# Output projection with routing: residual add on GpSimd, router's logits by column halves and a fold, another order on VectorE

**Profile.** The page is one execution under the profiler, slowest core; times in us unless marked ns, Lnnn a source line. Parts: engine busy times, 40 slices in busy tenths (PEclk is TensorE's granted clock), DMA queues, the critical chain, the costliest instruction groups (busy, mean ns, idle before and its releaser), DMA issues. The chain is left out here.

```text
span 2186.9 us, 40449 instructions
## 1 busy us (share of the span) xinstructions
PE 1983.7 (91%) x13272; PEld 1590.7 (73%) x13273; DVE 1582.0 (72%) x3149; ACT 1050.6 (48%) x2056; POOL 533.8 (24%) x571
## 2 busy tenths in 40 slices
PE   6999999998999987689999399999899998999976
PEld 3788888886787776378888278788687876778732
DVE  3558888986988888389998568664547674648757
ACT  2312111112888887144453267555436564647623
POOL 1013444430111153015654301001110101010055
PEclk8999999998999999789999599999999999999989
DMA  8686555665667577767777289975758797769978
GB/s 258 236 294 233 210 184 189 228 223 173 201 196 260 183 263 255 251 198 246 257 262 245 81 301 396 347 287 180 253 198 297 278 350 266 259 247 381 398 243 312
DMA packets 221315, 553.21 MB, mean 253 GB/s; under 512 B 28802, under 2 KB 43482, under 8 KB 219929
## 3 DMA queue, kind: packets, MB, share of 16 engines
q1 hardware_dynamic: 170891, 425.60, 55.6%
q0 software_dynamic: 25088, 75.71, 9.7%
q10 hardware_dynamic: 25239, 50.67, 6.7%
HBM read 456.95 MB, written 167.56 MB: 286 GB/s over the span
## 5 line engine op out<-in xcount | busy, mean ns | idle before, releaser
L2530 DVE TENSOR_TENSOR LO<-WIDE,HI 128x2048 fp32r<-128x2048 f32 x128 | 287.1, 2284 | 85.0 <-ACT HI L2452 85.0
L644 DVE SCALAR_TENSOR_TENSOR arena<-arena,tapw 128x512 f32<-128x512 f32 (+3 forms) x435 | 266.4, 691 | 0.0
L2452 ACT CAST HI<-WIDE 128x2048 fp32r<-128x2048 f32 x128 | 238.1, 1909 | 23.1 <-PEq L217 16.2
L2530 DVE TENSOR_TENSOR LO<-W2E,HI 128x2048 fp32r<-128x2048 f32 x64 | 143.8, 2289 | 93.3 <-ACT HI L2452 93.3
L445 POOL TENSOR_TENSOR STATS<-STATS,K 128x1 f32<-128x1 f32 x16 | 134.4, 8400 | 308.1 <-ACT H L497 308.1
L777 PE MATMUL PJ<-WIN_H,HTH 128*128 128x512 f32 x640 | 160.3, 392 | 5.0 <-ACT HTH L505 5.0
L787 PE MATMUL PJ<-WIN_L,HTH 128*128 128x512 f32 x640 | 158.7, 390 | 0.0
L781 PE MATMUL PJ<-WIN_H,HTL 128*128 128x512 f32 x640 | 158.2, 389 | 0.0
L2452 ACT CAST HI<-W2E 128x2048 fp32r<-128x2048 f32 x64 | 118.7, 1904 | 60.5 <-issue 60.5
L777 PEld LDWEIGHTS PJ<-WIN_H,HTH 128*128 128x128 f32 x640 | 118.6, 188 | 32.9 <-issue 9.1
L529 ACT ACTIVATE arena<-PJ 128x512 f32<-128x512 f32 x48 | 28.6, 601 | 231.5 <-PE PJ L787 231.5
(11 more groups left out here) (367 smaller groups left out, 4515.6 us busy)
## 6 DMA issues: line engine op xcount, KB each, us to landing
WIDE<-in_w_expert_gate SPq DMA_DIRECT2D x64, 1024.0 KB, 8.3
WIDE<-in_w_expert_up SPq DMA_DIRECT2D x64, 1024.0 KB
W2E<-in_w_expert_down SPq DMA_DIRECT2D x64, 1024.0 KB
expert_rows<-YE ACTq DMA_DIRECT2D x40, 512.0 KB
expert_rows<-NOROWS POOLq DMA_DIRECT2D x11, 1536.0 KB, 11.7
QN<-q_rows SPq DMA_DIRECT2D x48, 256.0 KB
KN<-out_new_k_prompt SPq DMA_DIRECT2D x48, 256.0 KB, 4.1
VN<-out_new_v_prompt SPq DMA_DIRECT2D x48, 256.0 KB, 3.9
```

Of the source, the lines that this page charges most:

```text
L644: ins = nc.vector.scalar_tensor_tensor(out=out, in0=src, scalar=tap, in1=out, op0=ALU.mult, op1=ALU.add)
L2452: nc.scalar.copy(HI[n][:, cols], raw[n][:, cols]).then_inc(hi_ready[n], 1)
L2530: nc.vector.tensor_tensor(LO[n][:, cols], raw[n][:, cols], HI[n][:, cols], ALU.subtract).then_inc(lo_ready[n], 1)
```

**Starting point.**

| what | us |
|---|---|
| time, median of 3 runs | 2188.47 (2188.36 to 2189.56) |
| profiled execution: its time, its span | 2188.47, 2186.9 |
| the stretch of this stage | about 930 to 1225 |
| in the round 1060 to 1076: TensorE, VectorE, ScalarE, GpSimd busy | 15.81, 15.08, 7.50, 9.26 |
| residual add on VectorE (128x1024), mean | 1.225 |
| VectorE's ranks, start to start of the next step (1067.04 to 1067.72) | 0.68 |
| VectorE's moments, the same (1069.08 to 1069.93) | 0.85 |
| ScalarE's tanh of one 128x128 piece, mean | 0.474 |
| first tanh of the round begins | 1062.49 |
| squares on ScalarE begin | 1065.23 |

**Task.**

```python
att = combine_branches(branches).reshape(B, T, D_ATT)
conv = silu(layernorm(causal_dwconv(cext, conv_w, conv_b), ln_g, ln_b))
x = x + gt1 * (concatenate([att, conv], axis=-1) @ w_out)        # 1024 x 1024
h2 = rmsnorm(x, g_n2) * (1 + sc2) + sh2
lg = h2 @ w_rg + b_rg                                            # 4 groups
grp = argmax(lg)
le = (h2 @ w_re + b_re).reshape(T, 4, 8)[grp]                    # 32 experts
top_p, top_i = top_k(softmax(le), 2)
```

**Change tried.** The residual add moves from VectorE to GpSimd, at the head of its round. The router's weights are padded from 36 to 64 columns and become the stationary operand: even eighths of the contraction go to partitions 0 to 63 of the result, odd ones to 64 to 127, with H2T's 128 columns moving. ScalarE copies that 128x128 result (LTS) to SBUF, between the attention half's copy and the tanh pieces. One more product with a constant of two stacked identities (FOLD) adds the halves and turns the result to rows; it stands behind the first eight matmuls of the next projection. VectorE's list changes its order: ranks and moments go ahead of swish, taking the logits and routing behind it, choosing behind the low part of the convolution half.

```diff
+                def add_rows(i, rows):
+                    pool.wait_ge(x2_half, i + 1)
+                    pool.wait_ge(x_in, i * 16 + 16)
+                    pool.sem_inc(placing, 1)
+                    pool.tensor_tensor(X2[0:rows], X2[0:rows], X[0:rows], ALU.add).then_inc(x2_ready, 1)
...
                 def round_(i):
+                    if there(i - 1):
+                        add_rows(i - 1, rows_of(i - 1))
...
+                def take_parts(i):
+                    act.wait_ge(parts_done, i + 1)
+                    wait(act, logits_done, i)
+                    nc.scalar.copy(LTS[:], LTP).then_inc(parts_taken, 1)
...
                         take_att(i + 1)
+                    if there(i - 1):
+                        take_parts(i - 1)
+                    if there(i + 1):
                         take_conv(i + 1)
...
                         gated(i - 1, rows_of(i - 1), which_of(i - 1))
                     if there(i - 3):
                         weigh(i - 3)
-                    if there(i - 1):
-                        added(i - 1, rows_of(i - 1))
                     if there(i):
                         att_rest(i)
+                    if there(i - 3):
+                        rank(i - 3, rows_of(i - 3))
+                    if there(i + 1, TILES - 1) and not (isinstance(i, int) and i < 0):
+                        moments(i + 1)
+                    if there(i):
+                        swish(i)
                     if there(i - 2):
                         take_logits(i - 2)
                         route(i - 2)
-                    if there(i):
-                        swish(i)
-                    if there(i - 3):
-                        rank(i - 3, rows_of(i - 3))
-                    if there(i - 2):
-                        choose(i - 2)
...
                     if there(i):
                         conv_rest(i)
+                    if there(i - 2):
+                        choose(i - 2)
...
                         products(MTH, WOH, ks, start=ks[0] == 0)
+                        if ks[0] == 0 and there(i - 2):
+                            fold(i - 2)
...
+                    for k in range(KD):
+                        half = k % 2 * (P // 2)
+                        mm = nc.tensor.matmul(LTP[half:half + P // 2], WR[:, k], H2T[:, k], start=k < 2, stop=k >= KD - 2)
+                    mm.then_inc(parts_done, 1)
+
+                def fold(i):
+                    pe.wait_ge(parts_taken, i + 1)
                     wait(pe, logits_taken, i)
-                    wait(pe, kstep, i * 2 - 2)
-                    for k in range(KD):
-                        mm = nc.tensor.matmul(LP[:], H2T[:, k], WR[:, k], start=k == 0, stop=k == KD - 1)
-                    mm.then_inc(logits_done, 1)
+                    wait(pe, kstep, i * 2)
+                    nc.tensor.matmul(LP, LTS[:], FOLD[:], start=True, stop=True).then_inc(logits_done, 1)
```

More of the change, by code:

```diff
@@ L1632, in output_projection_and_routing @@
         GATE, GAIN, SHIFT, G2 = sb("GATE2", [P, 2, D]), sb("GAIN2", [P, 2, D]), sb("SHIFT2", [P, 2, D]), sb("G2", [P, D])
-        LN, LNH, WR = sb("LN", [P, 2, KC]), sb("LNH", [P, 2, KC]), sb("WR", [P, KD, NR])
-        NB, ST, CC, X = sb("NB", [P, 3, DATT]), sb("STAT", [P, 3, 2 * HEADS]), sb("CC", [P, KC, P]), sb("X3", [P, D])
+        LN, LNH, WR = sb("LN", [P, 2, KC]), sb("LNH", [P, 2, KC]), sb("WR", [P, KD, P // 2])
+        NB, ST, CC = sb("NB", [P, 3, DATT]), sb("STAT", [P, 3, 2 * HEADS]), sb("CC", [P, KC, P])
+        X = sb("X3", [P, D])
         BM, BE, BW, BT, BD, BRC = (sb("BM", [P, HEADS]), sb("BE", [P, 3, HEADS]), sb("BW", [P, 3, HEADS]), sb("BT", [P, 3, HEADS]), sb("BD", [P, HEADS]), sb("BRC", [P, HEADS]))
         BS, MV, VE, RS, YT, TH = sb("BS3", [P, 6]), sb("MV3", [P, 2]), sb("VE3", [P, 1]), sb("RS3", [P, 1]), sb("YT3", [P, KC, P]), sb("TH3", [P, KC, P])
-        MIX, MTH, MTL = sb("MIX", [P, D]), sb("MT_H", [P, KD, P], F32R), sb("MT_L", [P, KD, P], F32R)
+        MIX = sb("MIX", [P, D])
+        sb("MIX_PAD", [P, P // 4])
+        MTH, MTL = sb("MT_H", [P, KD, P], F32R), sb("MT_L", [P, KD, P], F32R)
         HA = KD // 2
@@ L1658, in output_projection_and_routing @@
         tok_ready = sem("tok_ready")
+        FOLD, LTS = sb("FOLD", [P, NR]), sb("LTS", [P, P])
         CP, TPS, HPS, OP, SMALL = ps("CP3", [P, KC, P]), ps("TPS3", [P, KD, P]), ps("HPS3", [P, KD, P]), ps("OP3", [P, D]), ps("SMALL", [P, NR + 2 * NEXP])
-        LP, RP, NP_ = SMALL[:, 0:NR], SMALL[:, NR:NR + NEXP], SMALL[:, NR + NEXP:]
+        LTP, LP, RP, NP_ = HPS[:, 0], SMALL[:, 0:NR], SMALL[:, NR:NR + NEXP], SMALL[:, NR + NEXP:]
+        parts_done, parts_taken = sem("logit_parts_done"), sem("logit_parts_taken")
         weights_in, mods_in, gain_ready, preset = sem("w3_in"), sem("mods3_in"), sem("gain3_ready"), sem("preset")
@@ L1733, in round_ @@
                         sp.dma_start(WR[:, :, 0:GROUPS], t["w_router_group"][0].rearrange("(k p) n -> p k n", p=P)).then_inc(weights_in, 16)
-                        sp.dma_start(WR[:, :, GROUPS:], t["w_router_expert"][0].rearrange("(k p) n -> p k n", p=P)).then_inc(weights_in, 16)
+                        sp.dma_start(WR[:, :, GROUPS:NR], t["w_router_expert"][0].rearrange("(k p) n -> p k n", p=P)).then_inc(weights_in, 16)
                         sp.dma_start(BR[:, 0:GROUPS], t["b_router_group"].to_broadcast([P, GROUPS])).then_inc(bias_in, 16)
@@ L1756, in _ @@
                     pool.memset(SUMS[n][:], 0.0).then_inc(preset, 1)
+                pool.memset(WR[:, :, NR:], 0.0).then_inc(preset, 1)
+                pool.tensor_tensor(FOLD[:], const("ident")[:, 0:NR], const("ident")[:, P // 2:P // 2 + NR], ALU.add).then_inc(preset, 1)
                 def normalise(i):
@@ L1978, in gated @@
                     nc.vector.tensor_tensor(X2[0:rows], OP[0:rows], GATE[0:rows, which], ALU.mult).then_inc(x2_half, 1)
[L1980 to L1983, removed]
                 def shifted(i, rows, which):
@@ L2133, in round_ @@
                         dve.wait_ge(gain_ready, 2)
-                        dve.wait_ge(preset, 5)
-                    if there(i + 1, TILES - 1):
+                        dve.wait_ge(preset, 7)
+                    if isinstance(i, int) and i < 0:
                         moments(i + 1)
@@ L2212, in turn_h2 @@
                     pe.wait_ge(h2_ready, i + 1)
+                    wait(pe, parts_taken, i)
                     for k in range(KD):
@@ L2220, in logits @@
                         pe.wait_ge(weights_in, 32)
+                        pe.wait_ge(preset, 7)
+                    for k in range(KD):
[4 more added lines that the diff above has]
+                    pe.wait_ge(parts_taken, i + 1)
                     wait(pe, logits_taken, i)
-                    wait(pe, kstep, i * 2 - 2)
-                    for k in range(KD):
-                        mm = nc.tensor.matmul(LP[:], H2T[:, k], WR[:, k], start=k == 0, stop=k == KD - 1)
-                    mm.then_inc(logits_done, 1)
+                    wait(pe, kstep, i * 2)
+                    nc.tensor.matmul(LP, LTS[:], FOLD[:], start=True, stop=True).then_inc(logits_done, 1)
                 def ranks(i, rows):
@@ L2238, in round_ @@
                         project(i)
+                    elif there(i - 2):
+                        fold(i - 2)
                     if there(i - 1):
```

**Predicted.** A loop from MIX through tanh and swish to the next MIX was to bound the round: 5.6 + 4.4 + 6.7 = 16.7 us, 0.8 more; about 16 rounds give 13 us, the end about 1: 2202 us, range 2192 to 2211.

**After the run.** Change in run time: +0.48%.

The changed kernel takes 2199.14 us (median of 5 runs, 2195.53 to 2201.25) against 2188.47 before: 10.7 us more, ratio 1.0048, 95% interval 1.0035 to 1.0061.

The account below looks back on a forecast made before the run.

Parts of the forecast that it names:

- takes 1.23 us from VectorE: VectorE's work per round: the residual add goes to GpSimd, where ScalarE's squares don't need it before about 1065.2.
- the loop that was named as the cause: From one MIX through tanh, YT, swish and VectorE's list to the next: 16.7 us, 0.8 more per round.
- The copy's delay: On ScalarE, the partial logits' copy ahead of tanh takes about 0.45 us; tanh begins about 0.9 later.
- The list from swish to H: VectorE behind swish: old 3.50 us, less 0.68 for ranks and 0.85 for moments, plus 2.44 for routing, is 4.41.
- From H to MIX: VectorE's stretch from H to the end of MIX, claimed to stay 6.73 us.
- The logits by halves: On TensorE, the logits' 16 passes, 1.7 us before, were estimated at 1.0 us by halves.

**Why the prediction was right, and which step of it was not.**

- **Main cause.** The change made the kernel 10.7 us slower because the residual add on GpSimd holds up the VectorE instruction with two inputs from SBUF that meets it, until the add ends. In each round a VectorE product of 128x1 that had taken 0.16 us lasts 2.38 us, from the start to the end of GpSimd's add of 2.38 us, so moving 1.22 us of work off VectorE cost it 2.2. With only the add moved in the kernel before, the time was 2206.2 us against 2189.5 (ratio 1.0074). With the changed kernel's add put back on VectorE it was 2193.4 us (ratio to the kernel before 1.0025, where the change has 1.0048), which takes back about half of the loss; a second hold, told below, makes the rest. The Trainium skill has the rule in "SBUF — State Buffer", section "Who interferes with whom": "A DVE instruction with two SBUF inputs contends with a GpSimd instruction that reads SBUF". The trace agrees: the stalled product reads two inputs from SBUF, while with VectorE's list put in another order (2193.8 us, ratio 1.0029) instructions with an input from PSUM ran beside the same add at their usual 0.69 us.

- **The step that failed: "takes 1.23 us from VectorE".** The prediction counted the add as gone from VectorE. It named a loop as the cause: VectorE writes MIX, TensorE turns it, ScalarE evaluates tanh and writes YT, VectorE's swish reads that, and the rest of VectorE's list leads to the next MIX. ScalarE's copy of the partial logits, new ahead of tanh, was to delay tanh, so that VectorE waits and swish starts 5.6 us after MIX. In the changed kernel VectorE waits for nothing there: it arrives late, at 5.88, with tanh and YT ready at 5.38. With the copy moved behind tanh, which made YT ready at 4.68, swish still started at 5.86 and the kernel took 2199.2 us, no less than the change. So the loop that was named as the cause was the second hold, not the first.

- **The second hold is real.** With the add back on VectorE, swish waits 0.54 us for the last YT, at 16.6 us a round (16.7 were predicted), and the kernel is still 1.0025 times the one before. Only with the add back and the copy behind tanh did the time return to that of before (2189.0 us, ratio 1.0004, 0.9992 to 1.0017). The copy's delay was estimated at 0.9 us and was 0.7.

- **What was right.** The list from swish to H, VectorE's norm of the residual rows, was put at 4.41 us for the 3.50 of before, and took 4.44, since routing (2.44) came in behind swish and ranks and moments went out. From H to MIX it was 6.73 and is 6.76. That lengthening turns any delay in front of swish into a longer round: swish itself starts only 0.18 us later than before, and yet the round is 1.15 us longer. The logits by halves were put at 1.0 us and took 1.03 (start of the logits to start of the projection), where they had taken 1.71; TensorE was no longer what set the round (busy 15.7 of 17.1 us), so that brought nothing.

- **The total, and luck in it.** The prediction was 0.8 us in each of about 16 rounds and 1 us at the end, 13.5 in all. The trace has 1.1 us in each of twelve rounds (13.1), 1.2 back in the early rounds, and nothing at the end (47.17 us from the last MIX to the last logits taken, for 47.24): 11.9, where the two profiled executions are 12.3 us apart and the medians 10.7. So the size came out near the measured one partly by luck: a stall that was not counted made each round dearer, and the rounds were counted too high. The predicted loop without the stall, in the kernel with the add back on VectorE, costs 0.15 to 0.34%, which is 3 to 7 us. Why the early rounds are shorter was not looked into.

- **What stays open.** In the kernel with both holds removed a round takes 16.24 us over twelve, 0.28 more than before, which the median doesn't show outside its interval. TensorE waits 0.80 us there at the fold for the late copy, and VectorE takes the logits 0.2 us later behind swish for it than in the changed kernel. Whether a place for the fold without that wait would make the halves pay was not tried.

**What to carry to other kernels.**

Before an elementwise operation moves from a busy VectorE to GpSimd, list the VectorE instructions that will run beside it. Here even products of one column with two inputs from SBUF lasted until GpSimd's add ended (0.16 us became 2.38), so put instructions that read PSUM there, which kept their 0.69 us, or leave the operation where it is. The profile before can show the conflict already: here a GpSimd instruction on one column lasted 1.19 us, until its VectorE neighbour ended, for 0.18 elsewhere, so it was waiting, not working. And in a round that closes on itself, add up what stands behind the wait; work moved from ahead of the wait to behind it lengthens the round even when every engine has idle time, as with the add back on VectorE, where TensorE was busy 15.4 and VectorE 15.2 of a round of 16.6 us.

**What the runs showed of the hardware.**

The stall goes both ways. In the kernel before, GpSimd's sum of 128x1 (VE) takes 1.19 us, until VectorE's H ends beside it; in the changed kernel the same instruction falls among small routing steps and takes 0.18. First the kernel before, then the one after, from their timelines:

```profile
1069.93 1.28 DVE L1919 SCALAR_TENSOR_TENSOR H<-X,RSTD,GAIN 128x1024 f32<-128x1024 f32 x1
1070.08 1.19 POOL L1760 TENSOR_TENSOR VE<-MV,K 128x1 f32<-128x1 f32 x1 [2.26 <-DVE MV L1951]
```

```profile
1075.03 0.18 POOL L1767 TENSOR_TENSOR VE<-MV,K 128x1 f32<-128x1 f32 x1
```

Had these rows been read as waiting, the failed step could have been seen in the profile before.

The recorded start of GpSimd's add doesn't tell from when it holds VectorE. With the add alone moved, the product's record begins 0.37 us ahead of the add's; at its usual 0.16 us it would have ended 0.21 us before the add's record begins, and yet it lasts to the add's end. It wasn't GpSimd's DMA issue ahead of the add that held it: in the kernel before, the same product begins 0.45 us behind the start of the same issue, for 0.46 with the add moved, and takes 0.16. First the kernel before, then the one with the add alone moved:

```profile
1061.71 0.81 POOL L1821 DMA_DIRECT2D expert_rows<-NOROWS  x1
...
1062.16 0.16 DVE L2047 TENSOR_TENSOR W1R<-W1R,EV 128x1 f32<-128x1 f32 x1
```

```profile
1069.40 0.81 POOL L1830 DMA_DIRECT2D expert_rows<-NOROWS  x1
...
1069.86 2.78 DVE L2051 TENSOR_TENSOR W1R<-W1R,EV 128x1 f32<-128x1 f32 x1
...
1070.23 2.39 POOL L1810 TENSOR_TENSOR X<-X 128x1024 f32<-128x1024 f32 x1
```

Spans on GpSimd are rough, so which of the two really started first is open.

Two single rounds show the edges. In an early round of the kernel with the copy behind tanh, the product's record begins with the add's and it takes its 0.16 us; there the next instruction with two inputs from SBUF (CNT, 0.18 us elsewhere) lasts to the add's end:

```profile
980.90 2.43 POOL L1817 TENSOR_TENSOR X<-X 128x1024 f32<-128x1024 f32 x1 [6.90 <-DVE X L2002]
980.90 0.16 DVE L2066 TENSOR_TENSOR W1R<-W1R,EV 128x1 f32<-128x1 f32 x1
...
982.00 1.38 DVE L2071 TENSOR_TENSOR CNT<-CNT,AR 128x32 f32<-128x32 f32 x1
```

And in an early round of the kernel with the add alone moved, a copy of 128x4 (G), which has one input from SBUF, lasts 0.59 us instead of 0.17, from 969.46 to 970.05, where the add ends at 970.03. So two inputs from SBUF are not the only thing to look for.

GpSimd's add takes as long for 8 rows as for 128: 2.35 us for 8x1024 and 2.37 for 128x1024, in the last two rounds of the changed kernel.

```profile
1203.32 2.37 POOL L1817 TENSOR_TENSOR X<-X 128x1024 f32<-128x1024 f32 x1 [4.96 <-DVE X L2002]
...
1218.15 2.35 POOL L1817 TENSOR_TENSOR X<-X 8x1024 f32<-8x1024 f32 x1 [6.44 <-DVE X L2002]
```

The 16 logit passes of fp32, alternating in pairs between two halves of 64 columns, took 1.03 us together with 128 columns moving. The Trainium skill gives up to twice the rate for such halves ("TensorEngine Tiling (Array Packing)", section "Theoretical Speedup"); no run here has the same passes without halves, so the trace shows only the step from 1.71 us for the other form of the product.
